# Hybrid decoder layer on eight cores: order of the first expert loads, and who adds the gated embedding of the last three tiles

**Trace summary.** How to read it: one execution, slowest core, us unless ns; L and a number is a source line. 1 busy time by engine, 2 the same in 40 slices (tenths; PEclk the granted TensorE clock), 3 DMA queues, 4 the chain that set the end, 5 groups by cost and what they waited for, 6 DMA issues and landing times.

```text
span 1371.7 us, 25970 instructions; the slowest of 8 cores (1346.8 to 1371.7 us)
## 1 busy us (share of the span) xinstructions
PE 1061.7 (77%) x7882; PEld 699.4 (51%) x7882; DVE 690.9 (50%) x1228; ACT 675.8 (49%) x1105; POOL 590.6 (43%) x730
## 2 busy tenths in 40 slices
PE   2545557788888875833999999999997999484883
PEld 1222224444555553522777777777775777262431
DVE  2787678889989875562122222222221222025784
ACT  3776678888778772200433433333332333123773
POOL 6666674545452222114344445444443444111552
PEclk9866689999999987855899999999999999797997
DMA  8998899999988999299699999999999799947996
GB/s 180 196 134 142 140 145 138 142 142 148 142 179 121 139 140 191 107 148 188 153 236 235 235 225 235 227 234 230 218 202 240 189 237 213 227 140 280 289 285 179
DMA packets 75542, 259.67 MB, mean 189 GB/s; under 512 B 24070, under 2 KB 30982, under 8 KB 56080
## 3 DMA queue, kind: packets, MB, share of 16 engines
q0 software_dynamic: 48592, 144.04, 65.6%
q1 hardware_dynamic: 26816, 113.96, 25.5%
HBM read 432.78 MB, written 111.15 MB: 397 GB/s over the span
## 4 chain that ended last, share of the span: by engine, by line
PE 48%; DVE 16%; DMA 12%; issue 11%; ACT 7%; POOL 3%; DVEq 1%; another core or an unknown queue 1%; ACTq 0%; POOLq 0%; SPq 0%
PE ps L774 22%; PE ps L791 11%; DMA yscr<-sb_R 4%; PE ps L492 3%; DVE sb_R L1181 3%; PE ps L752 3%; DMA sb_R<-sb_R 2%; DMA sb_R<-wall,sb_R 2%; DVE sb_R L1277 2%; DMA sb_R<-h2scr,sb_R 1%; PE ps L656 1%; PE ps L837 1%; POOL sb_R L1715 1%; DMA sb_R<-ident 1%; DVE sb_R L1177 1%
## 5 line engine op out<-in xcount | busy, mean ns | idle before, releaser
L774 PE MATMUL ps<-sb_R 128*128 128x256 bf16 x3008 | 349.3, 274 | 12.8 <-DMA sb_R<-wall,sb_R 11.1
L774 PEld LDWEIGHTS ps<-sb_R 128*128 128x128 bf16 x3008 | 294.7, 98 | 66.6 <-issue 14.1
L1875 POOL DMA_INDIRECT yscr<-sb_R x94 | 94.8, 1009 | 295.7 <-DVE sb_R L1640 288.4
L1632 DVE TENSOR_TENSOR sb_R<-sb_R,ps 128x512 bf16<-128x512 f32 x94 | 64.6, 688 | 294.0 <-PE ps L774 292.1
L791 PE MATMUL ps<-sb_R 128*128 128x512 bf16 x752 | 179.8, 381 | 20.4 <-DVE sb_R L1632 20.4
L1640 DVE COPY sb_R<-ps 128x512 f32<-128x512 f32 x94 | 65.0, 692 | 179.9 <-PE ps L791 122.4
L1074 ACT ACTIVATE sb_R<-ps 128x512 f32<-128x512 f32 x94 | 56.2, 599 | 180.9 <-PE ps L774 180.1
L1068 ACT COPY sb_R<-ps 128x1024 bf16<-128x1024 bf16 x94 | 90.6, 1015 | 92.1 <-PE ps L752 92.1
L1860 POOL DMA_INDIRECT sb_R<-h2scr,sb_R x94 | 97.4, 1036 | 76.0 <-DVE sb_R L1609 39.9
L1081 ACT COPY sb_R<-ps 128x512 f32<-128x512 f32 x94 | 55.8, 593 | 140.6 <-PE ps L791 100.2
L791 PEld LDWEIGHTS ps<-sb_R 128*128 128x128 bf16 x752 | 71.0, 97 | 91.8 <-issue 24.8
(11 more groups left out here) (250 smaller groups left out, 2020.7 us busy)
## 6 DMA issues: line engine op xcount, KB each, us to landing
sb_R<-wall POOLq DMA_DIRECT2D x57, 1024.0 KB, 19.7
wbf<-wall POOLq DMA_DIRECT2D x39, 1024.0 KB, 29.1
sb_R<-wbf SPq DMA_DIRECT2D x39, 1024.0 KB, 15.8
sb_R<-xin SPq DMA_DIRECT2D x48, 512.0 KB, 18.4
sb_R<-yscr SPq DMA_DIRECT2D x16, 1024.0 KB, 8.1
xscr<-sb_R SPq DMA_DIRECT2D x16, 512.0 KB, 17.6
sb_R<-xscr SPq DMA_DIRECT2D x16, 512.0 KB, 9.0
sb_R<-sb_R POOLq DMA_DIRECT2D x16, 512.0 KB, 8.6
```

What stands on the lines that cost most here:

```text
L774: ins = pe.matmul(bank(b)[:, q * 256:(q + 1) * 256], lhsT=w_[:, c, f * P:(f + 1) * P], rhs=hTs[s % 2][:, c, :], start=(c == 0), stop=(c == 7))
L1632: dve.tensor_tensor(hid[s % 2][:, fp * 2:fp * 2 + 2, :], sgs[fp].rearrange("p (q t) -> p q t", q=2), bank(3 + 2 * fp).rearrange("p (q t) - ...
L1875: pool.indirect_dma_start(y_d, bass.IndirectOffsetOnAxis(ap=didx[:, blk:blk + 1], axis=0), Yb[k % NY], None, bounds_check=breg(2 * T_OWN - ...
```

**Old kernel.**

| what | before |
|---|---|
| median of three runs | 1375.13 us (1374.83 to 1381.11) |
| profiled execution, its own time | 1373.3 us |
| span of its slowest core (core 1), granted clock | 1371.7 us, 0.890 |
| spans of the other cores | 1346.8 to 1368.8 us |
| TensorE busy | 1061.7 us, 77% of the span |
| VectorE / ScalarE / GpSimd busy | 690.9 / 675.8 / 590.6 us |
| DMA | 259.67 MB, mean 189 GB/s |

**Reference program.**

```python
h2 = rmsnorm(x, g_ffn[i])
# 4 groups x 8 experts, top-1 group, then top-2 experts in it; SwiGLU experts, D=1024, F=512
x = x + hierarchical_moe(h2, ...)
gate = jax.nn.sigmoid(rmsnorm(x, g_ple[i]) @ w_ple_gate[i])
x = x + gate * (p[i] @ w_ple_proj[i])
...
return rmsnorm(x, g_final)
```

**Patch.** Before the experts, GpSimd now starts the first weight loads as soon as the last half tile of `h2` is written in SBUF (`t_hb`), without waiting for the stores of `xscr` and `h2scr` to land. It asks for the weights of experts 0 and 1 and the down weights of expert 2, then waits for the token lists and the `h2scr` stores, issues the gathers of the first four steps, and only then, with the waits on the `xscr` stores, loads gate and up weights of experts 2 and 3. In the tail, tiles 13 to 15 are added by VectorE (`zaddv`) in place of the DMA.

```diff
--- before.py
+++ after.py
@@ -312,7 +312,8 @@
         z_a1, z_sq, z_ms, z_rs, z_tr, z_h3T = n_hb.later(NU), n_sq.later(NU), n_ms.later(NU), n_rs.later(NU), n_tr.later(NU), n_hT.later(NU)
         z_a2, z_out, z_mul, z_h3, z_sg = l_uu.later(NU), l_bt.later(NU), l_scan.later(NU), l_ea.later(NU), l_gi.later(NU)
         z_pg, z_pp, z_sq2 = l_ga.later(NU), l_gx.later(NU), l_ra.later(NU)
-        z_h3d = l_gm.later(NT)
+        z_h3d, z_add = l_gm.later(NT), l_gs.later(NT)
+        ADD0 = 13
         z_ms2, z_rs2 = o_ms.later(NT), o_rs.later(NT)
         c_dve, c_act, c_fold = ev("c_dve"), ev("c_act"), ev("c_fold")
         xnL = [land(f"xnL{i}") for i in range(4)]
@@ -1129,7 +1130,7 @@
                     act.activation(sg[k % 8], bank(2 + k % 3), AF.Sigmoid, scale=ts1[k // 2][:, 2:3]).then_inc(*z_sg.do(k))
 
                 def zsq2(i):
-                    act.wait_ge(*zaL[i % 4].at(i // 4))
+                    act.wait_ge(*(zaL[i % 4].at(i // 4) if i < ADD0 else z_add.at(i - ADD0)))
                     if i >= 1:
                         act.wait_ge(*z_sq2.at(i - 1))
                     act.activation(tjunk[1], xt[i], AF.Square, accum_out=ts2[i][:, 0:1]).then_inc(*z_sq2.do(i))
@@ -1671,6 +1672,12 @@
                     dve.wait_ge(*z_pp.at(k))
                     dve.tensor_tensor(sg[k % 8], sg[k % 8], bank(5 + k % 3), ALU.mult).then_inc(*z_mul.do(k))
 
+                def zaddv(i):
+                    dve.wait_ge(*z_mul.at(2 * i + 1))
+                    dve.wait_ge(*(z_h3d if i % 2 else z_h3).at(i // 2))
+                    dve.wait_ge(*z_sq.at(i))
+                    dve.tensor_tensor(xt[i], xt[i], sgt[i % 4], ALU.add).then_inc(*z_add.do(i - ADD0))
+
                 def zfin(i):
                     if i == 0:
                         dve.wait_ge(*gfinL.at(0))
@@ -1687,6 +1694,8 @@
                             zcast(s + 2)
                     if 0 <= s - 1 < NT:
                         zmul(2 * (s - 1) + 1)
+                    if ADD0 <= s - 1 < NT:
+                        zaddv(s - 1)
                     if 0 <= s - 4 < NT:
                         zfin(s - 4)
 
@@ -1876,22 +1885,22 @@
                                                 bounds_check=breg(2 * T_OWN - 1), oob_is_err=False).then_inc(*YS[k % NY].do(k // NY))
 
 
-                for k in range(4, 8):
-                    pool.wait_ge(*t_tf.at(31)); pool.wait_ge(*t_sq.at(15)); pool.wait_ge(*t_hb.at(31)); pool.wait_ge(*xsS[k].at(1))
-                pool.wait_ge(*h2S[2].at(3)); pool.wait_ge(*h2S[3].at(3)); pool.wait_ge(*h2S[0].at(3)); pool.wait_ge(*h2S[1].at(3))
-                load_gu(0)
-                load_d(0)
-                load_gu(1)
-                load_d(1)
-                load_gu(2)
-                load_gu(3)
+                pool.wait_ge(*t_hb.at(31))
+                for E in range(2):
+                    load_gu(E)
+                    load_d(E)
+                load_d(2)
                 pool.wait_ge(*e_zero.at(3))
+                for k in range(4):
+                    pool.wait_ge(*h2S[k].at(3))
                 pool.wait_ge(*d_idx.at(0))
                 for i in range(4):
                     gather(i)
-                load_d(2)
-                for k in range(4):
+                for k in range(8):
                     pool.wait_ge(*xsS[k].at(1))
+                pool.wait_ge(*t_tf.at(31)); pool.wait_ge(*t_sq.at(15))
+                load_gu(2)
+                load_gu(3)
                 pool.memset(wov.bitcast(F32), 0.0).then_inc(*e_zero.do(4))
                 pool.wait_ge(*e_zero.at(4))
                 pool.wait_ge(*d_ov.at(0))
@@ -1938,7 +1947,7 @@
                 for s in range(NT + 4):
                     if s < NT:
                         zrs(s)
-                    if 0 <= s - 1 < NT:
+                    if 0 <= s - 1 < ADD0:
                         zadd(s - 1)
                     if 0 <= s - 3 < NT:
                         zrs2(s - 3)
```

**Estimate beforehand.** The prediction took weights to arrive at the pace of the DMA during the experts. It summed 1375 - 4 (start) - 4 (tail), with a little more if the queue is not quite full, to 1366 us; range 1355 to 1373 us.

**Outcome.** New time over old: 0.9971, so close to no change.

| what | before | after |
|---|---|---|
| median of 20 runs each | 1376.68 us | 1372.32 us |
| ratio, 95% interval | | 0.9971 (0.9957 to 0.9985) |
| profiled execution, its own time | 1373.3 us | 1374.24 us |
| span of its slowest core | 1371.7 us (core 1) | 1372.7 us (core 6) |

The change makes the kernel faster by 0.29%, some 4 us. The forecast was 1366 us, 9 us less than before. In some executions of a kernel the cores of one die, or of both, show a lower granted clock and a longer time; the medians are over all executions, the ratios and their intervals leave those out.

A forecast was written before the change was run, and what follows sets the result against it.

The forecast's parts named there:

- a little besides: Whole kernel: a little more gain than the two terms of 4 us, if the DMA queue is not quite full.
- TensorE starts about 17 us earlier: Start of the experts: first gather, behind seven weight loads instead of ten, lands near 633 us; TensorE starts about 17 us earlier.
- Most of those 17 us don't reach the end, because the weights come at the pace of the DMA: Experts: DMA engines are busy 0.99 of the time, so an earlier TensorE waits longer; only idle DMA time removed counts.
- The lead is lost in waits about 380 us later and further on: Experts: an earlier TensorE waits longer where it idles 8.4 us in 1030 to 1065 us and later 19.2 us for VectorE.
- late waits: Late in the experts: TensorE idle 8.4 us in 1030 to 1065 us, then 19.2 us for VectorE, read as late scatters.
- About 10 us of idle DMA time go, 5 to 7 come back, net 4 us: DMA queue: about 10 us idle at 655 to 668 us go, 5 to 7 return at 631 to about 641; net 4.
- The earlier start of the first loads gives nothing: Start of the experts: starting loads earlier adds nothing at the first gather, which waits for the token lists anyway.
- The tail gives 4 us: Tail: last addition falls from 7.11 to about 1.28 us, last scalings come about 5 us earlier, stores return about one.
- Slower, because the overflow load comes late and TensorE stops at a lower clock: Experts: expert 2 and overflow weights come late behind the gathers; some 12 us lost against 4 gained, 1383 us; slower: 0.03.

**Why the prediction was wrong.**

The main cause: the kernel is faster by about 4 us because VectorE adds the last three tiles; the new start of the experts gives nothing that can be measured. With the additions on VectorE alone the ratio to the kernel before was 0.9961 (0.9938 to 0.9985); with the new start alone it was 1.0008 (0.9990 to 1.0026). The forecast of 9 us counted two gains of about 4 us, one from each place and a little besides, and only the one of the tail was there. The step that failed is the 4 us net that the start was to bring: it was summed from about 10 us of idle DMA time removed and 5 to 7 us that come back, and 10.5 us came back.

- *TensorE starts about 17 us earlier.* Right in kind: VectorE's first expert product came 15.3 us earlier after the issue of the first gather (13.1 for 28.4 us, medians of eight cores). On the slowest core TensorE's wait for that gather fell from 23.2 to 6.2 us, 17.0 us as forecast. The gather waits for what is queued ahead of it on GpSimd's queue: from its issue to its landing the chain of waits shows 20.45 us where ten loads of 1 MB were asked for ahead of it, 11.06 us with nine, and 3.56 us with seven (each on the slowest core of its kernel). The Trainium skill, in "DMA: Bandwidth & Descriptors", section "Two DMAs through the same engine are not ordered", says that descriptors in one queue of an engine start in order; the three numbers agree with it.
- *Most of those 17 us don't reach the end, because the weights come at the pace of the DMA.* Right in kind; in fact none reached it. When the hole in the queue was closed, by asking for 2 MB of weights before the wait for the token lists, TensorE started 6.5 us later than in the changed kernel and was 6.4 us ahead of it at step 5; the ratio to the kernel before was 0.9928 (0.9904 to 0.9952). The DMA engines were then busy 0.96 to 0.99 of the time from 584 to 700 us on all eight cores, for 0.88 to 0.92 in the kernels before and after the change.
- *The lead is lost in waits about 380 us later and further on.* Wrong place. At step 5, some 80 us after the gather's issue, 1.9 of the 15.3 us were left: on the slowest core 2.5 us went in a wait for expert 2's weights, 8.1 in a wait for the first overflow load, 1.6 behind VectorE, and 4.4 because the matmuls after the first two waits ran slower. By step 15 the lead was gone, so that the late waits, on the same core 20.3 and 11.5 us before, 20.7 and 10.5 us after, had nothing left to take and show nothing by themselves. What shows it is the kernel that asked for 2 MB more ahead of the token lists: its lead of 8.2 us at step 5 was 8.2 us at step 30 and 5.8 us at the last of step 46, with late waits of 19.3 and 12.5 us. The late waits thus came earlier with TensorE and let most of that lead through. The forecast's reading of the longest of them, that VectorE is late there because of scatters, is borne out by the kernel before: VectorE waited 25.7 us, up to 1190.86 us, for a scatter to `yscr`, and TensorE's 19.2 us behind VectorE ended at 1193.22 us. VectorE's waits at 1010 to 1235 us (us in total, times, longest):

```profile
DVE sb_R L1640 <- DMA yscr<-sb_R: 31.8, 3, 25.7
```

- *About 10 us of idle DMA time go, 5 to 7 come back, net 4 us.* This is the step that failed. The 10 us went. But at 630 to 655 us the share fell to 0.58, 10.5 us of idle time: as much came back as went, and over 584 to 700 us the share was 0.89 on the slowest core before and after. The forecast took the queue to be busy with seven loads until 631 us and with gathers alone until 641. In fact the seven loads were done before the token lists came, at about 627 us (at 627 to 630 us the share was 0.00, on a core whose loads started at 582.72 us), the gathers filled little of the queue (a share of 0.30 at 625 to 645 us), and the weights of expert 2 were asked for only at 640.87 us. Asking for loads early did not help, because the next request waited for something else.
- *The earlier start of the first loads gives nothing.* Not shown by a run of its own, but it agrees with what was measured: they were issued 47.9 us ahead of the first gather instead of 45.3 (medians), and the whole new start gave nothing. Loads that start 2.6 us earlier also end earlier, and so make the hole longer, which the forecast left out.
- *The tail gives 4 us.* Right in size, for a reason that is right in part. From the last product of the experts to the end of the core, the four kernels in which VectorE adds took 135.3 to 137.7 us, and the two in which the DMA adds 139.3 and 139.6. The last addition took 1.23 us instead of 7.11. From the start of that addition to the end of the last scaling it is 7.8 us on the slowest core, instead of 10.8. The forecast had the last scalings 5 us earlier, and one of those lost again in the stores. The stores lost nothing: from the last scaling to the end of the core it is 8.4 us after and 8.6 before. What the timeline shows is that reciprocal roots on GpSimd, at 1.37 us where they had taken 0.55, set the distance of the last scalings. That the forecast's 4 us fit all the same is partly luck.
- *Slower, because the overflow load comes late and TensorE stops at a lower clock.* The wait was there, 8.1 us on the slowest core, and after it the granted clock was 0.50 at 682.3 to 687 us, the lower of its two levels (1.2 GHz), so that the same 32 matmuls took 6.52 instead of 3.72 us. With the other waits its price was what TensorE had won, not more. Putting that load ahead of expert 3's weights removed the wait and moved the time to the next step: step 5 came at 79.4 for 80.5 us after the first gather, and the ratio to the kernel before was 0.9979 (0.9959 to 0.9998).

Open: between step 5 and the last of step 46 the kernels with the new start take 515.6 to 518.7 us, and those with the old start 513.1 and 513.5. No run isolates these 2 to 5 us. Part of them is the rest of the lead, lost by step 15, and part may be the spread between cores and executions.

**What to carry to other kernels.**

Where a busy DMA queue feeds the engine, as here, a start that is moved earlier is worth only the idle time that the queue loses; look for the hole in the DMA share before and after, in the same stretch, and count both. Keep enough requests in the queue to cover the wait for the data that the next request needs, even if the first gather lands later for it. And follow the lead step by step over all cores: it tells at which step it is lost, which the share of busy time does not.

**What the runs showed of the hardware.**

GpSimd's reciprocal root of 128 numbers took 0.55 us at the end of the kernel before, where VectorE was idle, and 1.37 to 1.40 us in the changed kernel's last three tiles, where it was issued while VectorE's scaling of 128x1024 ran. The last one of the tail takes 0.55 us on all eight cores of the kernel before, and 1.37 or 1.38 us on all eight of the changed one. In the kernel before, the root at 1343.47 us, issued while a scaling ran, took 1.38 us too. The last one before:

```profile
1361.17 0.55 POOL L1705 TENSOR_TENSOR sb_R<-sb_R 128x1 f32<-128x1 f32 x1
```

In the changed kernel the scaling runs from 1361.24 to 1362.53 us and the root from 1361.56 to 1362.93, so it ends 0.4 us after VectorE is done. The Trainium skill, in "SBUF — State Buffer", section "Who interferes with whom", says that a VectorE instruction with two inputs in SBUF contends with a GpSimd instruction that reads SBUF, and that this contention is an exclusive lock; the scaling has two such inputs, and these times agree. Faster additions on VectorE so brought the scalings close together and put the roots behind them.

With 2 MB more of weights asked for ahead of the first gather, the changed kernel became faster by a further 0.43% of the time before (ratio 0.9928 against 0.9971) although TensorE's first step came 6.5 us later. The two ratios come from different sets of runs, but their intervals, 0.9904 to 0.9952 and 0.9957 to 0.9985, do not overlap.
